# Two gate sigmoids placed later in ScalarE's program

### Which function is being tuned?

```python
br_hg = jnp.einsum('btc,cd->btd', y_hg, w_br_hg)
br_att = jnp.einsum('btc,cd->btd', o_att.reshape(B, T, ATT_WIDTH), w_br_att)
merged = jax.nn.sigmoid(g_hg) * br_hg + jax.nn.sigmoid(g_att) * br_att
out = jnp.einsum('btd,de->bte', merged, w_out)
```

### What does the change do?

`gates(6)` followed `merged_high(0)`, and `gates(7)` followed `merged_high(1)`, ahead of the `cut` of the weight block of m = 4 and 5. Now `gates(6)` follows `merged_high(2)`, and `gates(7)` follows `merged_high(3)` and the `cut` of the weight block of m = 6 and 7. No instruction is added or taken away, and the loads on SyncE's queue keep their order.

```diff
                 if c % 2 == 1 and part == 1:
                     m = c // 2
                     merged_high(m)
-                    if m + GLD < KD:
-                        gates(m + GLD)
                 if n in ended:
                     for g in {OUT0 - 1: (OUT0 + 1, OUT0 + 2, OUT0 + 3)}.get(ended[n], (ended[n] + 2,)):
                         cut(g)
+                if c % 2 == 1 and part == 1 and m + 4 in range(GLD, KD):
+                    gates(m + 4)
```

### What does the profiler show before the change?

The page is one execution under the profiler, slowest core; times in us unless marked ns, Lnnn a source line. Parts: engine busy times, 40 slices in busy tenths (PEclk is TensorE's granted clock), DMA queues, the critical chain, the costliest instruction groups (busy, mean ns, idle before and its releaser), DMA issues.

```text
span 833.7 us, 13533 instructions
## 1 busy us (share of the span) xinstructions
PE 744.1 (89%) x5359; PEld 651.1 (78%) x5359; DVE 556.4 (67%) x1020; ACT 391.6 (47%) x651; POOL 44.7 (5%) x39
## 2 busy tenths in 40 slices
PE   6999999999999999788899699999458988898784
PEld 6979999999998999566689699999346766666531
DVE  3245966988527787898752455755638888879537
ACT  4347942656345422345455323111227877778502
POOL 0000000000000000000000000000011111010065
PEclk9999999999999999999999899999559999999977
DMA  8341131222233250440104933802427999999263
GB/s 245 96 143 60 52 101 52 67 65 66 80 120 105 80 177 2 150 145 29 66 15 170 330 117 106 301 37 70 170 68 245 370 388 382 381 374 391 74 226 114
DMA packets 92800, 129.86 MB, mean 156 GB/s; under 512 B 8577, under 2 KB 75137, under 8 KB 92737
## 3 DMA queue, kind: packets, MB, share of 16 engines
q1 hardware_dynamic: 87072, 112.21, 39.9%
q0 software_dynamic: 3360, 12.06, 4.3%
q10 hardware_dynamic: 2304, 4.72, 1.5%
HBM read 109.02 MB, written 19.81 MB: 155 GB/s over the span
## 4 chain that ended last, share of the span: by engine, by line
PE 66%; DVE 14%; issue 7%; ACT 6%; DMA 5%; SPq 1%; POOL 0%; ACTq 0%; DVEq 0%; POOLq 0%
PE pp L813 25%; PE pw L1134 12%; PE pp L1011 6%; PE pp L1157 5%; PE pp L793 3%; PE pw L871 2%; ACT w_hi L1226 2%; DVE w_lo L1672 2%; PE pp L1120 2%; PE pw L980 1%; DVE Lm L1861 1%; DMA xtok<-in_x_sample_dram 1%; PE pw L1198 1%; PE pw L1033 1%; PE pw L960 1%
## 5 line engine op out<-in xcount | busy, mean ns | idle before, releaser
L813 PE MATMUL pp<-x_hi,w_hi 128*128 128x288 f32 (+1 forms) x608 | 187.9, 309 | 2.6 <-DVE w_lo L1672 1.2
L813 PE MATMUL pp<-x_lo,w_hi 128*128 128x288 f32 (+1 forms) x608 | 179.6, 295 | 0.0
L813 PE MATMUL pp<-x_hi,w_lo 128*128 128x288 f32 (+1 forms) x608 | 179.4, 295 | 0.0
L813 PEld LDWEIGHTS pp<-x_hi,w_hi 128*128 128x128 f32 (+1 forms) x608 | 114.9, 189 | 10.4 <-issue 7.4
L813 PEld LDWEIGHTS pp<-x_lo,w_hi 128*128 128x128 f32 (+1 forms) x608 | 113.9, 187 | 0.2
L813 PEld LDWEIGHTS pp<-x_hi,w_lo 128*128 128x128 f32 (+1 forms) x608 | 113.7, 187 | 0.0
L1672 DVE TENSOR_TENSOR w_lo<-w_raw,w_hi 128x2048 fp32r<-128x2048 f32 (+1 forms) x30 | 67.1, 2237 | 47.3 <-ACT w_hi L1226 47.1
L2103 DVE TENSOR_TENSOR glo<-wgu,ghi 128x1024 fp32r<-128x1024 f32 x64 | 76.7, 1220 | 22.4 <-ACT ghi L1502 22.3
L1502 ACT ACTIVATE ghi<-wgu 128x1024 fp32r<-128x1024 f32 x64 | 65.7, 1052 | 25.9 <-DMA wgu<-in_w_up_dram 25.9
L1134 PE MATMUL pw<-ghi,xTh 128*112 128x512 f32 x128 | 53.2, 416 | 16.9 <-issue 16.8
L1607 POOL DMA_INDIRECT xg<-x_d,stok x16 | 19.9, 1247 | 730.9 <-DVE stok L2122 605.4
(11 more groups left out here) (327 smaller groups left out, 1670.0 us busy)
## 6 DMA issues: line engine op xcount, KB each, us to landing
w_raw<-in_w_in_dram SPq DMA_DIRECT2D x23, 1024.0 KB, 5.6
wgu<-in_w_gate_dram SPq DMA_DIRECT2D x16, 1024.0 KB, 11.8
wgu<-in_w_up_dram SPq DMA_DIRECT2D x16, 1024.0 KB, 15.0
wd<-in_w_down_dram SPq DMA_DIRECT2D x16, 1024.0 KB, 9.4
ys_d<-ysb SPq DMA_DIRECT2D x16, 448.0 KB, 11.2
gates_d<-gring ACTq DMA_DIRECT2D x16, 288.0 KB, 2.1
w_raw<-in_w_out_dram SPq DMA_DIRECT2D x4, 1024.0 KB, 5.3
gates_early<-gates_d SPq DMA_DIRECT2D x4, 576.0 KB, 4.4
```

The costliest lines, as they stand in the source:

```text
L813: mm = pe.matmul(pp[0:wide, b, 0:HT], lw, rx, start=(k == 0 and y == 0), stop=(k == last and y == 2))
```

### How fast was the old version?

| what | us |
| --- | --- |
| time, median of three runs (lowest, highest) | 833.03 (832.37, 834.75) |
| the profiled execution: its own time | 835.57 |
| its span in the trace | 833.7 |
| busy in the span: TensorE matmuls | 744.1 |
| busy: VectorE | 556.4 |
| busy: ScalarE | 391.6 |
| median of a `w_raw` load from `w_in`, issue to landing | 5.6 |
| issue of the second `w_raw` load for the weight block of m = 4 and 5 | at 452.31 |

### What was predicted before the run?

The prediction took TensorE to set the pace in the branch stage, except for one idle of 6.26 us. Its terms, 4.7 + 2.5 = 7.2 us, gave 833.0 - 7.2 = 825.8; it predicted 826.0 us, range 823.5 to 829.0.

### Did it help?

The kernel now needs 0.9% less time.

The kernel takes 826.75 us as the median of four runs (824.47 to 828.08), against 833.63 us (832.37 to 834.75) before, now with a fourth run. The ratio is 0.991, with a 95% interval of 0.9893 to 0.9927: 6.1 to 8.9 us faster.

What follows compares the result with a forecast made beforehand.

Steps and rivals of the forecast that it cites:

- The first term: Branch stage: the next weights' copy starts some 4.7 us earlier, TensorE restarting near 467.5 after about 1.5 us idle.
- The second term: Branch stage, 48 matmuls after the idle: if the short idle leaves the clock at full speed, 2.5 us more saved.
- The way to a slower time: TensorE meets queued output weights, its clock dropping there and in the expert stage: about 836 us; chance of slower 0.02.
- Did it all reach the end?: Behind the branch stage: everything hangs on this chain, so nearly all of the 7.2 us was expected at the end.

### Why was the prediction right?

**The main cause.** ScalarE runs its program in order, and that program had it wait for the load of gate block 7, data needed far later, ahead of the copy of the next weights, which were already there (requested at 452.31, landed 8.5 us later at 460.8). That copy holds up VectorE, and with it the PSUM bank that TensorE waits for. It started 6.20 us after the second sum (`gsum` 1) and now starts 1.39 us after it (463.27 - 461.88); TensorE's idle time went from 6.26 to 1.44 us. That the wait is the cause, and not the 2.3 us of sigmoid work, was shown by keeping both waits and moving only the sigmoids: TensorE still stood still for 5.03 us and the kernel took 833.9 us, against 835.0 us of the kernel before on that chip, a gain not clear of zero. The Trainium skill, in "TensorE: Matmul & The Clock Gate", section "Architectural detail: the array is 16× 32×32, not 1× 128×128", calls ScalarE's queue strictly first in, first out. The trace agrees: the copy, with its weights there since 460.8, started only at 467.54, behind the sigmoid.

**The first term, 4.7 us of earlier restart, was right.** The time from the second sum to the restart of TensorE fell from 10.84 to 6.03 us, 4.81 us. The idle time left was put at about 1.5 us and measured 1.44. One figure in its support was low: the weights were taken to be there because such a load usually lands in 5.6 us; here it took 8.5 us in the kernel before and 8.8 in the one after, where the weights were there at 461.4, still some 2 us before the copy began.

**The second term, 2.5 us of clock, was right, and it was a condition that could have failed.** It held if the short idle time left the clock alone. The 48 matmuls behind it took 6.64 us instead of 9.17, so 2.53 us came back in the traced execution. That it was the standing still that had cost them was shown by filling the idle time with 44 matmuls in the old order: the restart stayed where it was, the 48 matmuls took 6.65 us, and the kernel came out 3.2 us faster (1.3 to 5.1). How near the condition was to failing shows the kernel in which only gate block 7 moved: with 2.59 us of idle time the clock fell nevertheless, the 48 matmuls took 7.96 us, and the kernel gained 4.3 us instead of the whole.

**The sigmoid of gate block 6.** The prediction named it as holding the high part of the sum until 463.32, and counted it within the first term without saying what it is worth. Placed behind the high part of the sum, but still ahead of gate block 7, it brought nothing (835.85 against 834.98 us): the load of gate block 7 came last, and ScalarE waited 2.89 us for it instead of 2.49. Gate block 6 behind the copy, with gate block 7 in its old place, was not run; with both sigmoids moved and both waits kept, TensorE restarted 1.2 us earlier. Once gate block 7 is out of the way, the move of gate block 6 shortens the idle time from 2.59 to 1.44 us; in the traced executions the clock then also stayed up, which makes 7.96 - 6.64 = 1.3 us more. What this move is worth depends on which wait ends last.

**The way to a slower time did not come, with room to spare.** It was that TensorE, early, would meet the output weights still queued behind the residual and norm loads. The list of DMA issues of the kernel after, for 448 to 470 us (count, KB, us from issue to landing), has the first of these loads:

```profile
w_raw<-in_w_out_dram SPq DMA_DIRECT2D x1, 1024.0 KB, 18.1
```

It does wait long behind the others. Issued at 467.56 (row below) it landed about 485.7, and the copy that needs it starts at 489.83 without a wait for it in the trace: some 4 us to spare. A later one of these loads does hold the chain, for 5.45 us from 507.41, but it did so before too, for 5.46 us from 514.21. The issue on SyncE's queue and the copy, in the timeline of the kernel after:

```profile
467.56 40.22 SPq L575 DMA_DIRECT2D w_raw<-in_w_out_dram  x4
...
489.83 1.90 ACT L1226 ACTIVATE w_hi<-w_raw 128x2048 fp32r<-128x2048 f32 x1
```

**Did it all reach the end?** Inside the stage 7.34 us were gained, at the end the medians differ by 6.9 us, with an interval of 6.1 to 8.9 that holds both. The predicted 826.0 us lie 0.75 us from the measured 826.75. The 11.2 us between the spans of the two profiled executions are not the change's alone: later on, 72 matmuls of the output projection took 9.92 us in the one before and 8.31 in the one after. The chains of the kernel before, of the one after, and of the kernel in which only gate block 6 moved, behind the high part of the sum:

```profile
565.80 9.92 PE pp L1011 x72
```

```profile
558.97 8.31 PE pp L1011 x72
```

```profile
567.28 8.31 PE pp L1011 x72
```

The last of these kernels gained nothing, and yet has the short time there; so these 1.6 us are not tied to the gain of the change. With them the chains stand 8.4 us apart where the first tokens of the expert stage are fetched (606.81 and 598.37). The rest, 2.8 us, arose in the expert stage and behind it and was not separated.

### What carries over to other kernels?

On an engine that runs in order, a wait belongs as late as its data are needed: look at what stands behind the wait in the program, not at the work that it guards. When TensorE stands still behind such a chain, count the idle time and the slower matmuls after it as two terms. The second can turn on the last microsecond of idle time: here 2.59 us left it at 1.3 us, and with 1.44 us it was gone. Filling the gap with matmuls that nobody reads is a cheap way to measure the second term by itself.

### What did the runs show of the hardware that was not expected?

A pause of TensorE of 2.59 us was enough here for its clock to fall. After 1.44 us of idle time the next 48 matmuls ran at 2.4 GHz, the full level (granted clock 1.00), in 6.64 us; after 2.59 us the granted clock was 0.50, the lower level of 1.2 GHz, and they took 7.96 us; after 5.03, 6.26 and 6.55 us of idle time they took 8.03, 9.17 and 8.68 us. The cost does not grow evenly with the idle time: the pause of 6.55 us cost less than that of 6.26, and 5.03 us hardly more than 2.59. Nor does the length of a pause alone say when the clock falls: in the pause of 5.03 us it was still full four microseconds after TensorE had stopped, in that of 2.59 us it had fallen before the restart. What decides it is not shown, and each of these figures is one execution. The cost went with the time that the low level lasted after the restart: about 3.0, 3.1, 4.6 and 5.6 us of it, read in windows of 0.25 us, for 1.3, 1.4, 2.0 and 2.5 us more than 6.64. Windows (stretch, length, busy time and instructions of PE, PEld, DVE, ACT and POOL, granted clock, DMA share, GB/s): after the pause of 2.59 us, after that of 1.44, and within that of 5.03:

```profile
470.50:473.00 2.50, 2.50 (x11) 2.50 (x12) 2.02 (x4) 0.32 (x1) 0.00 (x0) 0.50 1.02 417
```

```profile
468.00:473.00 5.00, 5.00 (x38) 5.00 (x39) 3.60 (x8) 1.74 (x2) 0.00 (x0) 1.00 1.04 411
```

```profile
468.50:472.50 4.00, 0.00 (x0) 0.00 (x0) 1.94 (x1) 1.91 (x1) 0.00 (x0) 1.00 1.06 394
```

The chains of the kernel in which the waits stayed, and of the one in which only gate block 6 moved:

```profile
473.28 8.03 PE pp L813 x48
```

```profile
472.59 8.68 PE pp L813 x48
```

The Trainium skill, "TensorE: Matmul & The Clock Gate", section "What's actually happening", says that the reduced clock is the default, and that activity releases it. That agrees with the filled gap, which kept the full clock (1.00 from 470 to 475 us), and with the matmuls that ran slowly only for a first while after each longer pause, 3.0 to 5.6 us.
